# Gate products of a token mixer: four token chunks in four column groups of the array

### What is the reference?

```python
def hybrid_mixer(x, w_in, b_gate, ...):
    u = x @ w_in                                   # (B, 2048, 1024) @ (1024, 2568)
    qk = silu(causal_conv(u[..., OFF_Q:OFF_V], w_conv))
    ...
    gates = (u[..., OFF_G:OFF_O] + b_gate)         # 8 columns: 4 heads x (input, forget)
    i_pre, f_pre = gates[..., :4], gates[..., 4:]
    h = mlstm_chunkwise(q, k, v, i_pre, f_pre)     # per head: log-sigmoid, running sums and maxima per chunk
    ...
    return concatenate([y_m, y_p]) @ w_out

def reference(x, ...):
    for l in range(4):
        x = layer_norm(ALPHA * x + hybrid_mixer(x, ...))
        x = layer_norm(ALPHA * x + squared_relu_mlp(x, w_ff1[l], w_ff2[l]))
```

### What does the change do?

The gate product of a segment is split by its four chunks of 128 tokens. For each of the eight slices of the contraction there are four matmuls of 128 columns, one for each chunk; chunk c uses columns 32c to 32c+7 of the array and writes partitions 32c to 32c+7 of the PSUM bank. The bias is loaded to four places, ScalarE copies four 8 x 128 blocks, and four DMAs store them; the waits count accordingly. The planner's assumed costs of the step are changed too.

```diff
--- before.py
+++ after.py
@@
 
 N_BANKS = {"dconv": 0, "silu": 0, "gt2": 2, "oo": 2, "dc": 2, "gt0": 0, "hn": 0, "cast0": 0, "lns1": 0, "lna1": 0, "lns2": 0, "lna2": 0}
 U = 0.2157
-PE_US = {"gate": 8 * U, "o": 8 * U, "pool": 8 * U, "proj": 8 * U, "v": 8 * U, "outp": 8 * U, "f1": 8 * U, "f2": 8 * U, "conv": 4 * U,
+PE_US = {"gate": 0.9, "o": 8 * U, "pool": 8 * U, "proj": 8 * U, "v": 8 * U, "outp": 8 * U, "f1": 8 * U, "f2": 8 * U, "conv": 4 * U,
          "pmap": U, "gt1": 0.13, "gt2": 0.34, "gt3": 0.22, "ktr": 0.22, "s": 0.22, "oo": 0.45, "dc": 0.24, "ht": 0.22, "tr0": 0.45, "tr1": 0.45, "tr2": 0.45}
 SEM = 0.12
 
@@
 
     k, l, s, i = x.kind, x.l, x.s, x.i
     if k == "gate":
-        return [("ACT", 0.67, ["PE"], 1), ("SP", 8.5, ["ACT"], 0)]
+        return [("ACT", 0.85, ["PE"], 1), ("SP", 9.5, ["ACT"], 0)]
     if k == "o":
         return [("ACT", 1.9 if i == 0 else 0.6, ["PE"], 1)]
     if k == "gt0":
@@
         DG = [CA0[:, 256 * i:256 * i + 256].bitcast(BF16).rearrange("p (a c) -> p a c", c=128) for i in range(2)]
         PB = [sb(f"PB{i}", [128, 528], BF16) for i in range(2)]
         WS = sb("WS", [128, 512], F32)
-        G8 = WS[0:8, :]
+
+        GC = [WS[32 * c:32 * c + 8, 0:128] for c in range(4)]
         CA = [CA0[:, :], WS[:, :]]
         DF = [sb(f"DF{i}", [128, 512], BF16) for i in range(2)]
         KTOK = [sb(f"KTOK{i}", [128, 4, 128], BF16) for i in range(2)]
@@
         INVC = sb("INVC", [128, 16], F32)
         PRM2T = sb("PRM2T", [128, 8 * L], F32)
         WCVT = sb("WCVT", [128, 32 * L], F32)
-        BG = sb("BG", [8, 4], F32)
+        BG = sb("BG", [128, 4], F32)
         WP = [sb(f"WP{i}", [128, 4, 128], BF16) for i in range(1)]
         GW = sb("GW", [128, 8, 8], BF16)
         PS = [es.enter_context(nc.psum_tensor(f"PS{i}", [128, 512], F32)) for i in range(8)]
@@
                 g = l * 4 + s
                 if kind == "gate":
                     q.wait_ge(act_gate, 6 * g + 1)
-                    e.dma_start(out=gscr_d[l, s], in_=G8).then_inc(g8_stored, 16)
-                    q.wait_ge(g8_stored, 16 * (g + 1))
+                    for c in range(4):
+                        e.dma_start(out=gscr_d[l, s, :, c * 128:(c + 1) * 128], in_=GC[c]).then_inc(g8_stored, 16)
+                    q.wait_ge(g8_stored, 64 * (g + 1))
                     if g:
                         q.wait_ge(dve_gate, gate_v(*prior(l, s), 19))
                     e.dma_start(out=GI[0:16, :], in_=gscr_d[l, s, 0:4, :].rearrange("g (c t) -> (g c) t", t=128)).then_inc(gi_landed, 16)
@@
                 tok = slice(s * SEG, (s + 1) * SEG)
                 if kind == "gate" and g == 0:
 
-                    q.wait_ge(prm_landed, 16 * 4)
+                    q.wait_ge(prm_landed, 16 * 7)
                     if 2 in emptied:
                         q.wait_ge(*emptied[2])
                     e.transpose(out=PS[2][:, 0:8 * L], in_=PRMS[0:8 * L, 0, :], identity=IDENTF[0:8 * L, 0:8 * L])
@@
                     q.wait_ge(gw_landed, 16 * (l + 1))
                     xb_in(q, l, s)
                     for k in range(8):
-                        ins = e.matmul(ps[0:8, 0:512], lhsT=GW[:, k, :], rhs=XB[:, k, tok], start=k == 0, stop=k == 7)
+                        for c in range(4):
+                            p = s * SEG + c * 128
+                            ins = e.matmul(ps[32 * c:32 * c + 8, 0:128], lhsT=GW[:, k, :], rhs=XB[:, k, p:p + 128], start=k == 0, stop=k == 7,
+                                           tile_position=(0, 32 * c))
                     ins.then_inc(full[banks[0][0]], 1)
                 elif kind in ("o", "pool", "proj"):
                     if kind == "o":
@@
             e.dma_start(out=PRMS[4 * L:8 * L, 0, :], in_=pool_scale_d.rearrange("l (h c) -> (l h) c", c=128)).then_inc(prm_landed, 16)
             e.dma_start(out=PRMS[0:32 * L, 1, :], in_=w_conv_d.rearrange("l j (k c) -> (l j k) c", c=128)).then_inc(prm_landed, 16)
             with nc.allow_non_contiguous_dma(reason="tiny bias"):
-                e.dma_start(out=BG[0:8, 0:L], in_=b_gate_d.rearrange("l g -> g l")).then_inc(prm_landed, 16)
+                for c in range(4):
+                    e.dma_start(out=BG[32 * c:32 * c + 8, 0:L], in_=b_gate_d.rearrange("l g -> g l")).then_inc(prm_landed, 16)
             for kind, l, s, i, b, banks, sq in steps:
                 g = l * 4 + s
                 if kind in ("lna1", "lna2"):
@@
                     e.activation(out=XB[:, :, t * 128:(t + 1) * 128], in_=ps, func=AF.Identity).then_inc(act_xb[w], 1)
                 elif kind == "gate":
                     ps = bank(banks[0])
-                    q.wait_ge(prm_landed, 16 * 4)
+                    q.wait_ge(prm_landed, 16 * 7)
                     q.wait_ge(dve_df, g * 4)
-                    q.wait_ge(g8_stored, 16 * g)
+                    q.wait_ge(g8_stored, 64 * g)
                     q.wait_ge(act_silu, g * 8)
-                    e.activation(out=G8, in_=ps[0:8, 0:512], func=AF.Identity, bias=BG[0:8, l:l + 1]).then_inc(act_gate, 1)
+                    for c in range(4):
+                        r = slice(32 * c, 32 * c + 8)
+                        ins = e.activation(out=GC[c], in_=ps[r, 0:128], func=AF.Identity, bias=BG[r, l:l + 1])
+                    ins.then_inc(act_gate, 1)
                 elif kind == "gt0":
                     q.wait_ge(gf_landed, 16 * (g + 1))
                     e.activation(out=GF[:, :], in_=GF[:, :], func=AF.Exp, scale=-1.0).then_inc(act_gate, 1)
...
```

### Where does the old version spend its time?

The page is one execution under the profiler, slowest core; times in us unless marked ns, Lnnn a source line. Parts: engine busy times, 40 slices in busy tenths (PEclk is TensorE's granted clock), DMA queues, the critical chain, the costliest instruction groups (busy, mean ns, idle before and its releaser), DMA issues.

```text
span 2888.7 us, 48197 instructions; the slowest of 8 cores (2872.9 to 2888.7 us)
## 1 busy us (share of the span) xinstructions
PE 2801.5 (97%) x14770; PEld 1334.6 (46%) x14770; DVE 1849.1 (64%) x4174; ACT 1245.3 (43%) x2012; POOL 591.1 (20%) x1058
## 2 busy tenths in 40 slices
PE   6799999999999999999999999999999999999997
PEld 2444444444444444444444444444444444444443
DVE  2646564676666776767666776667766676667436
ACT  4444535363523645245452554425444254533111
POOL 4343314211111121211211121111111111111000
PEclk9999999999999999999999999999999999999999
DMA  9869898976666765755757566666666566566642
GB/s 205 111 87 155 122 138 131 142 120 95 97 97 103 111 95 88 107 92 98 108 84 113 89 100 100 97 107 97 92 104 98 100 95 105 89 103 107 113 73 73
DMA packets 283505, 306.28 MB, mean 106 GB/s; under 512 B 12120, under 2 KB 274936, under 8 KB 283256
## 3 DMA queue, kind: packets, MB, share of 16 engines
q0 software_dynamic: 272512, 269.04, 63.3%
q1 hardware_dynamic: 10496, 34.09, 4.2%
q10 hardware_dynamic: 248, 0.08, 0.0%
HBM read 563.56 MB, written 8.65 MB: 198 GB/s over the span
## 4 chain that ended last, share of the span: by engine, by line
PE 89%; DMA 5%; DVE 2%; issue 2%; ACT 1%; POOL 0%; another core or an unknown queue 0%; DVEq 0%; ACTq 0%; POOLq 0%; SPq 0%
PE PS L999 29%; PE PS L1009 29%; PE PS L895 14%; PE PS L982 7%; PE PS L937 3%; DMA MR<-w_in 3%; PE PS L991 2%; DMA FR<-w_ff 1%; PE PS L879 1%; DMA GW<-w_in 1%; PE PS L925 1%; PE PS L918 0%; PE PS L965 0%; PE PS L955 0%; PE PS L956 0%
## 5 line engine op out<-in xcount | busy, mean ns | idle before, releaser
L999 PE MATMUL PS<-XB,FR 128*128 128x512 bf16 x4096 | 919.0, 379 | 2.2 <-DMA FR<-w_ff 2.1
L1009 PE MATMUL PS<-FR,H 128*128 128x512 bf16 x4032 | 909.4, 380 | 6.7 <-DVE H L1377 2.8
L999 PEld LDWEIGHTS PS<-XB,FR 128*128 128x128 bf16 x4096 | 396.6, 98 | 464.8 <-issue 6.8
L1009 PEld LDWEIGHTS PS<-FR,H 128*128 128x128 bf16 x4032 | 389.4, 98 | 459.9 <-issue 15.3
L1149 ACT ACTIVATE H<-PS 128x512 bf16<-128x512 f32 x512 | 294.5, 595 | 465.4 <-PE PS L999 465.1
L895 PE MATMUL PS<-XB,MR 128*128 128x512 bf16 x1984 | 465.2, 383 | 10.6 <-DMA MR<-w_in 10.2
L1377 DVE TENSOR_TENSOR H<-H 128x512 bf16<-128x512 bf16 x388 | 165.0, 426 | 382.3 <-ACT H L1149 376.4
L1390 DVE TENSOR_TENSOR XF<-XF,PS 128x512 f32<-128x512 f32 x384 | 256.2, 684 | 139.9 <-PE PS L1009 139.0
L895 PEld LDWEIGHTS PS<-XB,MR 128*128 128x128 bf16 x1984 | 187.6, 98 | 225.2 <-issue 22.7
L1037 ACT ACTIVATE XH<-XF 128x1024 bf16<-128x1024 f32 x112 | 118.5, 1058 | 340.4 <-DVE XF L1371 339.7
L676 POOL DMA_DIRECT2D FR<-w_ff x143 | 129.2, 904 | 597.5 <-PE PS L999 293.2
(11 more groups left out here) (145 smaller groups left out, 2808.8 us busy)
## 6 DMA issues: line engine op xcount, KB each, us to landing
FR<-w_ff POOLq DMA_DIRECT2D x143, 1024.0 KB, 10.5
MR<-w_in POOLq DMA_DIRECT2D x77, 1024.0 KB, 10.2
MR<-w_out POOLq DMA_DIRECT2D x32, 1024.0 KB, 10.8
XF<-x SPq DMA_DIRECT2D x16, 512.0 KB, 16.1
LNG<-ln_g SPq DMA_DIRECT2D x16, 512.0 KB, 6.4
LNB<-ln_b SPq DMA_DIRECT2D x16, 512.0 KB, 8.1
y<-XF SPq DMA_DIRECT2D x16, 512.0 KB, 3.1
FR<-w_in POOLq DMA_DIRECT2D x3, 1024.0 KB, 50.7
```

The costliest lines, as they stand in the source:

```text
L999: ins = e.matmul(ps[:, :], lhsT=W[:, k, (j % 4) * 128:(j % 4 + 1) * 128], rhs=XB[:, k, tok], start=k == 0, stop=k == 7)
L1009: ins = e.matmul(ps[:, :], lhsT=H[:, j, p:p + 128], rhs=W[:, j, :], start=j == 0, stop=j == 7)
```

### How long did it take before?

| | before |
|---|---|
| time, median | 2893.07 us |
| profiled execution: its time, span of its slowest core | 2890.5 us, 2888.7 us |
| TensorE (PE) busy | 2801.5 us, 97% |
| VectorE (DVE) busy | 1849.1 us, 64% |
| ScalarE (ACT) busy | 1245.3 us, 43% |
| GpSimd (POOL) busy | 591.1 us, 20% |
| granted TensorE clock, mean of the slowest core | 0.992 |
| chain that ended last, by engine | PE 89%, DMA 5%, DVE 2%, issue 2%, ACT 1% |

### What was predicted before the run?

The prediction took TensorE, busy for 97% of the span, to bound the kernel. Sixteen gate products saving 0.7 us each gave 11 us, with the rest small or some microseconds either way: 2882 us, from 2869 to 2898.

### Faster or slower?

The edit hardly moved the run time (-0.33%).

The changed kernel takes 2882.83 us (median), the kernel before 2892.18 us on the same chip: 9.4 us less, a ratio of 0.9967 with an interval from 0.9957 to 0.9977. The profiled execution took 2884.49 us; its slowest core spans 2882.6 us, and the mean over all eight cores fell from 2880.4 to 2875.4 us. On the two chips of the experiments, leaving out runs in which a whole die was slowed, most runs of the forms without column groups had some cores at a mean clock of 0.981 to 0.986 and took 2892 to 2906 us, which none of eleven runs with column groups did (why is open), so beside the ratios there the undisturbed runs of before, with all cores at 0.987 or more, are a reference of their own: 2888.84 to 2890.57 us on the first chip, 2886.21 and 2888.47 us on the second.

A forecast was written before the change was run, and what follows sets the result against it.

The forecast's parts named there:

- two steps that cancel: Gate product: it takes about 1.1 us, saving 0.7 us; and the whole saving comes off the end, sixteen times.
- the groups run side by side: Gate product on TensorE: 1.8 us if four column groups run one after another, 0.45 us if fully side by side.
- The price of a product: Gate product on TensorE: about 1.1 us, because 32 weight loads and 32 instructions still have to pass.
- The feared slower side: Gate product: narrow weight loads of 88 ns not hidden, 2.8 us per product, adding 16 us and giving 2909 us.
- all that a product loses comes off the end: All sixteen gate products: whatever the change takes from one shortens the kernel, 16 x 0.7 = 11 us.
- The other terms: ScalarE's copy of 0.68 us becomes four, perhaps 1.3 us together; one store becomes four; steps reorder; called small.
- The reordered steps: Planner: changed costs reorder the steps a little, some microseconds either way.
- the first product's gain pays for the longer copy at the start: Kernel start: copy, store and reload stand in the chain; the first product, 3.59 us when cold, gains enough to cover the copy.

### Why was the prediction right in the time, and wrong in two steps that cancel?

The kernel became 9.4 us faster, from 2892.18 to 2882.83 us, because four matmuls of 128 columns in four column groups run side by side: a gate product holds TensorE, which sets the end, for 0.55 us in place of 1.82 us. That is worth 21.6 us in all (15 x 1.27, and 2.5 us in the first), and less than half of it comes off the end. The forecast, 11 us less, was met by luck: it took the saving of a product for about half of what it was, and took all of it to reach the end.

- **That the groups run side by side** was left open, between 1.8 us for a product (one after another) and 0.45 us (fully side by side). It was the second: four matmuls start within 12 ns, the next four 56 ns later, which makes 0.45 us, and 0.10 us pass before the next product, as in every form. With the same 32 matmuls in one column group the product took 1.88 us and the kernel was no faster (ratio 1.001, 0.9994 to 1.0026). The factor is 1.88 / 0.55 = 3.4, and four without the 0.10 us. The Trainium skill, in "TensorE: Matmul & The Clock Gate", section "Part 3: Packing small matmuls — row/col tiling", gives 2.38 times for three column tiles with 512 columns; no run here has three, and the trace agrees in kind.
- **The price of a product was mis-sized.** The prediction took 1.1 us, as 32 weight loads and 32 instructions still have to pass. They do, but four at a time: the 512 loads of 88 ns cover 7.3 us in four column groups and 29.8 us in one, so the loads overlap too. The saving of a product is 1.27 us where 0.7 us was forecast. The feared slower side, loads that aren't hidden, didn't occur in either form.
- **That all that a product loses comes off the end** was the other wrong step, and it hid the first. The prediction saw at one product, the ninth, that the chain runs through TensorE alone and that the next product follows at once, and concluded that the saving reaches the end sixteen times. What counts is the next wait, not the next matmul: in the profile before the change the chain that ended last passes by the second, the fourth and the fifth gate product on all eight cores. The fifth, in the first segment of the second layer, shows it. TensorE waits for the norm's copy two steps behind it, and from the start of the product to the end of that wait 6.35 us pass whatever the product takes: the product became 1.27 us shorter and the wait 1.27 us longer, 3.89 us in place of 2.62. The granted clock, which had stayed full there in all eight cores, halved in all eight for 3.4 to 6.8 us, from within the wait or just behind it, and the stretch to the next gate product took 167.1 us in place of 165.4.
- **The longer wait is what brings the clock down there, not the column groups.** In the old form, without column groups, a product cut to two matmuls in that one segment gave the same wait of 3.9 us, the same half clock in all eight cores and 167.4 us for the stretch. In the new form with the product there computed three times over, the wait was 3.0 us, the clock halved in four cores only, and these took 166.5 to 167.8 us where the other four took 164.8 to 164.9. The count goes with the wait: over all eight profiles the clock halved there in 3 of 32 cores at 2.6 us, in 4 of 8 at 3.0 us and in 24 of 24 at 3.9 us. What decides between cores with the same wait is open; and as the wait and the product share the same 6.35 us, a longer wait and less work before it can't be told apart here.
- **The sum over the kernel**, as means of the cores in the profiles: products −21.6 us; gaps of TensorE over 0.1 us +11.6 us (54.2 to 65.8); half clock +5.1 us (14.7 to 19.8 us lost). That makes −4.9 us; measured in the same two profiles are −5.0 us as a mean of the cores and −6.0 us in the time (2890.5 to 2884.49). With the planner's old order of steps the same sum is −21.6 + 7.5 + 7.0 = −7.1 us, and measured were −6.5 us. There the sixteen stretches, each from one gate product to the next, can be set beside those of before: the first became 1.1 us longer, the fifth 2.0 and the seventh 0.7, and the other thirteen 0.2 to 1.4 us shorter. These sums rest on one profile of each, which differ by some us from core to core, so the shares are rough. Which wait takes how much was shown for one segment; for the others (weights that land later than TensorE is ready for them, pooling) the grown waits are read from the traces and were not tried.
- **The other terms were small, as forecast.** The reordered steps alone changed the time by a ratio of 0.9997 (0.9981 to 1.0012). Four copies and four stores alone gave 1.0001 (0.9991 to 1.0012); a copy takes 4 x 358 ns = 1.4 us, forecast was 1.3 us. That the first product's gain pays for the longer copy at the start did not hold: the issue of four stores on one queue, 2.4 us until the fourth is issued, comes on top, and the gates are back about 1.1 us later.

### What carries over to other kernels?

A product with few output columns can be cut along its moving side and put into the four column groups of the array; it then costs TensorE less than a third. Before the saving is multiplied by its count, look at each place for the first wait of the engine behind it, and whether the place is on the chain that ended last at all: where a wait for another engine or a weight load follows within a few steps, the saving only lengthens it. A wait that grows can cost more than it absorbs, if the clock falls after it, so the granted clock belongs beside the list of waits.

### What did the runs show of the hardware that was not expected?

- The clock reacted to a change of about 1 us in one wait. At the wait of 2.6 us it fell to half in 3 of 32 cores (four profiles), at 3.0 us in 4 of 8, at 3.9 us in 24 of 24 (three profiles), with about the same work around it; at half clock matmuls of 512 columns follow each other after 427 ns in place of 216.
- A matmul of 128 columns follows the last one after 56 ns in the same column group. With four column groups, four start within 8 to 12 ns, and the next four 56 ns after them. The change to the next product costs 0.10 us more in each of the three forms.
